# The trailing-pool map moved from the activations to the projection's weights

**Profile.** One profiled execution on the slowest core, in us unless ns is written; L12 is line 12 of the kernel. 1 busy time (PEld: TensorE's weight loads), 2 busy tenths in 40 slices (PEclk: granted clock), 3 DMA queues, 4 the chain that ended last, 5 costly groups with the idle time before them and its releaser, 6 DMA issues.

```text
span 2456.6 us, 49580 instructions; the slowest of 8 cores (2454.1 to 2456.6 us)
## 1 busy us (share of the span) xinstructions
PE 2374.9 (97%) x15872; PEld 1533.9 (62%) x15872; DVE 1834.7 (75%) x3646; ACT 1326.7 (54%) x2463; POOL 195.0 (8%) x365
## 2 busy tenths in 40 slices
PE   1999999999999999999999999999999999999997
PEld 0566666666666666666665666666666566666664
DVE  3788868996787877986678855887667885588756
ACT  4434546994433464896543333588534333468843
POOL 0110000000011000010001000000000100100000
PEclk9999999999999999999999999999999999999998
DMA  9737864672537774575493636345315264644413
GB/s 259 132 73 146 197 137 78 150 182 56 87 52 132 170 171 79 92 145 122 94 180 94 121 62 102 61 77 87 65 29 102 49 116 74 108 67 81 78 18 70
DMA packets 79437, 257.65 MB, mean 105 GB/s; under 512 B 9040, under 2 KB 21328, under 8 KB 79184
## 3 DMA queue, kind: packets, MB, share of 16 engines
q0 software_dynamic: 46944, 170.41, 42.3%
q1 hardware_dynamic: 32240, 84.07, 11.3%
HBM read 416.39 MB, written 8.46 MB: 173 GB/s over the span
## 4 chain that ended last, share of the span: by engine, by line
PE 87%; ACT 4%; DVE 4%; issue 3%; DMA 1%; SPq 1%; DVEq 0%; ACTq 0%
PE PS L490 87%; ACT segs L719 2%; DMA xT<-xs 1%; DVE segs L946 1%; SPq L1467 1%; ACT L719 1%; DVE xT L946 1%; DVE lns L943 0%; ACT xT L719 0%; DVE big L946 0%; ACT hT L719 0%; DVE xT L943 0%; ACT rows L907 0%; ACT lns L719 0%; DVEq L278 0%
## 5 line engine op out<-in xcount | busy, mean ns | idle before, releaser
L490 PE MATMUL PS<-hT,wsl 128*128 128x362 bf16 (+9 forms) x9312 | 1467.1, 312 | 55.9 <-ACT hT L719 43.4
L490 PEld LDWEIGHTS PS<-hT,wsl 128*128 128x128 bf16 x9312 | 902.8, 98 | 531.2 <-issue 67.5
L490 PE MATMUL PS<-big,wsl 128*128 128x298 bf16 (+6 forms) x3264 | 519.8, 311 | 0.0
L490 PEld LDWEIGHTS PS<-big,wsl 128*128 128x128 bf16 x3264 | 318.5, 98 | 163.5
L946 DVE SCALAR_TENSOR_TENSOR segs<-segs,vecs_s 128x362 f32<-128x362 f32 (+5 forms) x528 | 305.5, 579 | 37.5 <-ACT segs L719 4.4
L719 ACT ACTIVATE segs<-PS,vecs_s 128x364 f32<-128x364 f32 (+14 forms) x456 | 247.3, 542 | 139.0 <-PE PS L490 97.5
L719 ACT ACTIVATE segs<-segs,vecs_s 128x298 f32<-128x298 f32 (+5 forms) x528 | 295.5, 579 | 38.8 <-DVE segs L946 16.4
L719 ACT ACTIVATE segs<-PS,hb 128x362 f32<-128x362 f32 (+6 forms) x288 | 156.3, 549 | 289.9 <-PE PS L490 259.7
L946 DVE SCALAR_TENSOR_TENSOR big<-PS,vecs_s,segs 128x362 bf16<-128x362 f32 (+13 forms) x444 | 252.4, 577 | 77.3 <-PE PS L490 62.6
L1398 POOL DMA_DIRECT2D wsl<-wstream x274 | 147.7, 540 | 1735.0 <-PE PS L490 1649.5
L946 DVE SCALAR_TENSOR_TENSOR segs<-segs,PS 128x362 f32<-128x362 f32 (+6 forms) x288 | 147.8, 516 | 174.3 <-PE PS L490 129.5
(11 more groups left out here) (96 smaller groups left out, 1701.4 us busy)
## 6 DMA issues: line engine op xcount, KB each, us to landing
wsl<-wstream POOLq DMA_DIRECT2D x274, 512.0 KB, 8.3
rows<-wada SPq DMA_DIRECT2D x83, 512.0 KB, 7.0
rows<-wstream POOLq DMA_DIRECT2D x46, 512.0 KB, 7.6
big<-wada SPq DMA_DIRECT2D x13, 512.0 KB, 13.6
rows<-xs SPq DMA_DIRECT2D x8, 576.0 KB, 4.7
rows<-wpool SPq DMA_DIRECT2D x8, 512.0 KB, 14.5
xT<-xs SPq DMA_DIRECT2D x2, 1448.0 KB, 32.5
rows<-bv SPq DMA_DIRECT2D x4, 512.0 KB, 8.7
```

Of the source, the lines that this page charges most:

```text
L490: return p.e.matmul(out, lhsT, rhs, start=start, stop=stop)
```

**Old kernel.**

- median of 3 runs: 2457.53 us (2456.42 to 2457.99)
- profiled execution: time, span: 2458.13 us, 2456.6 us
- TensorE busy (matmul): 2374.9 us, 97% of the span, 15872 matmuls
- VectorE, ScalarE, GpSimd busy: 1834.7 (75%), 1326.7 (54%), 195.0 us (8%)
- chain that ended last: TensorE 87%, ScalarE 4%, VectorE 4%, issue 3%, DMA 1%
- TensorE's waits, ScalarE's `hT`: 43.4 us in 5 waits, the longest 38.6
- granted TensorE clock, cores: 0.994 to 0.996

**Computes.**

```python
ada = (c_act @ w_ada[l] + b_ada[l])[:, None, :]        # shift, scale, gate, twice
h = x * (1.0 + sc1) + sh1
z = h @ w_in[l] + b_in[l]                              # 9 x 1024 wide
zb, zc, zx, zu, zv, zp, zg = jnp.split(z, split_points, axis=-1)
y_a = (zb * causal_dwconv(zc * zx, conv_a[l])) @ w_a_out[l]
y_b = spatial_gating(...) @ w_b_out[l]
y_c = multiscale_pool(zp, w_pool[l], pool_scale[l])
#   four groups of 256 channels, windows 2, 4, 8, 16:
#   d = trailing_mean(zp[group]) - zp[group];  y_c[group] = (d @ w_pool[l, group]) * scale
g_a, g_b, g_c = jnp.split(jax.nn.sigmoid(zg), 3, axis=-1)
merged = g_a * y_a + g_b * y_b + g_c * y_c
x = layer_norm(ALPHA * x + gt1 * (merged @ w_o[l]), ...)
# second sub-layer: up-projection, depthwise convolution of width 3, gelu, down-projection
```

**Change tried.** The pool map is linear, and the trailing mean works on positions alone, so the map can stand ahead of the mean. The diff multiplies the input projection's pool columns by the scaled map on the chip (`fold`, with `fold_bias` for the bias), once for each layer while tile 0 passes; the product takes a weight place of its own, is stored to HBM, and is loaded back for tile 1 in place of the original slot. Branch 2 then has a gate projection and no product. Slots 3 and 4 of the very first stage are issued behind the landing of the second piece of the input (`x0_1`) rather than behind the last modulation row, as slot 5 was. Of the 24 modulation rows done beside layer 0's up-projection, the last 8 move to the down-projection. A few waits are renamed to match, and the host lays the pool columns out transposed.

```diff
-        for i in range(NPLAN):
+        items = [i for n in range(NPLAN) for i in ([n, ("F", PZ.index(n))] if run == 0 and n in PZ else [n])]
+        for i in items:
+            if isinstance(i, tuple):
+                p = min(allowed_mix, key=lambda q: stamp[q])
+                count += 1
+                stamp[p] = count
+                place[l, run, i] = p
+                before[l, run, i] = held.get(p)
+                held[p] = (l, run, i)
...
+        return ("pz", l, run, 2 * i[1] + 1, 2)
+    if run == 0 and i in PZ:
+        return ("fold", l, PZ.index(i), 3)
...
-                    p.wait_ge("w%d" % PLACE[l, run, i], l, run, i)
+                    if i not in PZ:
+                        p.wait_ge("w%d" % PLACE[l, run, i], l, run, i)
+                    elif run == 0:
+                        i = ("F", PZ.index(i))
+                        p.wait_ge("foldw", l, i[1], k // 2)
+                    else:
+                        p.wait_ge("wf", l, PZ.index(i))
...
+                def fold(jp):
+                    i = PZ[jp]
+                    w = slot(l, 0, i)
+                    for f in range(4):
+                        b, was = take(("fold", l, jp, f), ("foldw", l, jp, f))
+                        p.wait_ge(*was)
+                        p.wait_ge("w%d" % PLACE[l, 0, i], l, 0, i)
+                        p.wait_ge("wpl", l, 0, 2 * jp + 1)
+                        for r in range(2):
+                            for kc in range(2):
+                                at = kc * 1024 + (2 * f + r) * 128
+                                ins = mm(PS[:, b, r * 256:(r + 1) * 256], w[:, at:at + 128], wpl[:, 2 * jp + kc, :], kc == 0, kc == 1, 256)
+                        end(ins, "fold", l, jp, f)
+
+                def fold_bias():
+                    b, was = take(("fb", l), ("fbias", l))
+                    p.wait_ge(*was)
+                    p.wait_ge("wpl", l, 0, 3)
+                    p.wait_ge("derr", l)
+                    for c in range(8):
+                        for kc in range(2):
+                            at = 2 * (c // 2) + kc
+                            ins = mm(PS[:, b, c:c + 1], wpl[:, at, (c % 2) * 128:(c % 2 + 1) * 128], binb[:, l, at:at + 1], kc == 0, kc == 1, 1)
+                    end(ins, "fb", l)
+
                 for gg in range(8):
+                    if gg == 7 and run == 0:
+                        fold(PAIRS[0])
...
-                    else:
-                        b, was = take(("py",) + key, ("gy",) + key)
-                        p.wait_ge(*was)
-                        p.wait_ge("wpl", l, run, 7)
-                        p.wait_ge("dt", l, run, jp, s, 0)
-                        p.wait_ge("dt", l, run, jp, s, 1)
-                        d = segs[:, 5 + s, :].bitcast(BF16)
-                        for kc in range(2):
-                            ins = mm(PS[:, b, 0:hi - lo], wpl[:, 2 * jp + kc, jj * 128:(jj + 1) * 128], d[:, kc * 400:kc * 400 + hi - lo], kc == 0, kc == 1, hi - lo)
-                        end(ins, "py", *key)
-                        group_done()
-
+
+                if run == 0:
+                    fold_bias()
...
+                                if run == 0 and (jj, br) == (1, 1):
+                                    fold(jp - 1)
...
-            ks = [(l, k) for k in range(40, 48)] + ([(1, k) for k in range(16)] if l == 0 else [])
+            ks = [(l, k) for k in range(40, 48)]
             t0, t1 = T("ua", l, 0, 2, 0) + 6.0, T("ug", l, 0, 17, 2)
-            return [(k, t0 + (n + 0.5) * (t1 - t0) / len(ks)) for n, k in enumerate(ks)]
+            if l == 1:
+                return [(k, t0 + (n + 0.5) * (t1 - t0) / 8) for n, k in enumerate(ks)]
+            ts = [t0 + (n + 0.5) * (t1 - t0) / 16 for n in range(16)]
+            t0, t1 = T("dn", l, 0, 0, 0) + 2.0, T("dn", l, 0, 6, 1)
+            ts += [t0 + (n + 0.5) * (t1 - t0) / 8 for n in range(8)]
+            return list(zip(ks + [(1, k) for k in range(16)], ts))
...
-                act(rows[:, c % 2, at + e0:at + hi], bank("pz", l, run, c, s)[:, 0:hi - e0], AF.Identity, bias=V(l, V_BIN + 40 + c)).then_inc(*log.sig("q", l, run, c, s))
+                act(rows[:, c % 2, at + e0:at + hi], bank("pz", l, run, c, s)[:, 0:hi - e0], AF.Identity, bias=fb[:, l, c:c + 1]).then_inc(*log.sig("q", l, run, c, s))
+
+            def folded_weights(l, jp):
+                i = ("F", jp)
+                w = slot(l, 0, i).rearrange("p (c r m) -> p r c m", c=2, r=8)
+                for f in range(4):
+                    yield T("fold", l, jp, f) + 0.1
+                    if f == 0:
+                        was = BEFORE[l, 0, i]
+                        if was is not None:
+                            a.wait_ge(*slot_done(*was))
+                            if isinstance(was[2], tuple):
+                                a.wait_ge("fst", was[0], was[2][1])
+                    a.wait_ge("fold", l, jp, f)
+                    act(w[:, 2 * f:2 * f + 2], bank("fold", l, jp, f)[:, 0:512].rearrange("p (r c m) -> p r c m", r=2, c=2), AF.Identity).then_inc(*log.sig("foldw", l, jp, f))
...
-                    stt(th[:, 0:n], th[:, 0:n], 1.0, bank("py", *key)[:, 0:n], ALU.add, ALU.mult).then_inc(*log.sig("gy", *key))
+                    if br < 2:
+                        v.wait_ge("py", *key)
+                        got = bank("py", *key)[:, 0:n]
+                    else:
+                        v.wait_ge("dt", l, run, j // 2, s, j % 2)
+                        got = segs[:, 5 + s, :].bitcast(BF16)[:, (j % 2) * 400:(j % 2) * 400 + n]
+                    stt(th[:, 0:n], th[:, 0:n], 1.0, got, ALU.add, ALU.mult).then_inc(*log.sig("gy", *key))
...
-                chains += [bias_rows(l, run), pool_weights(l, run)]
+                chains += [bias_rows(l, run)] + ([pool_weights(l, run), folded_bias(l)] if run == 0 else [])
...
-                    g.wait_ge("ada0_13" if i < 3 else "ada0_15" if i < 5 else "x0_1" if i == 5 else "x0_2")
+                    g.wait_ge("ada0_13" if i < 3 else "x0_1" if i < 6 else "x0_2")
                 g.e.dma_start(out=slot(l, run, i), in_=wstream[l, i]).then_inc(*log.land("w%d" % p, l, run, i))
...
+                        if run == 1 and i in PZ:
+                            continue
...
+            def folded_store(l, jp):
+                yield T("pz", l, 0, 2 * jp, 0) + 0.5
+                d.wait_ge("foldw", l, jp, 3)
+                if jp != PAIRS[0]:
+                    d.wait_ge("fst", l, jp + 1)
+                d.e.dma_start(out=folded[4 * l + jp], in_=slot(l, 0, ("F", jp))).then_inc(*log.land("fst", l, jp))
+
+            def folded_load(l, jp):
+                was = BEFORE[l, 1, PZ[jp]]
+                yield T(*slot_done(*was)) + 0.1
+                d.wait_ge(*slot_done(*was))
+                if isinstance(was[2], tuple):
+                    d.wait_ge("fst", was[0], was[2][1])
+                d.wait_ge("fst", l, 0)
+                if jp != PAIRS[0]:
+                    d.wait_ge("wf", l, jp + 1)
+                d.e.dma_start(out=slot(l, 1, PZ[jp]), in_=folded[4 * l + jp]).then_inc(*log.land("wf", l, jp))
...
+        for jp in range(4):
+            w = mats["w_in"][l][:, 5120 + 256 * jp:5376 + 256 * jp]
+            wstream[l, PZ[jp]] = w.T.reshape(2, 128, D).transpose(1, 0, 2).reshape(128, SLOT)
```

More of the change, by code:

```diff
@@ L169, in norm_number @@
     return ORDER.index((l, run)) * 6 + (3 if kind == "f" else 0) + s
+PZ = [WHERE["w_in", 0, 40 + 2 * jp][0] for jp in range(4)]
 def slot_places():
@@ L200, in last_in_row @@
     at = ORDER.index((l, run))
-    mine = [k for k in PLACE if PLACE[k] == NW + r and ORDER.index(k[:2]) < at]
+    mine = [k for k in PLACE if PLACE[k] == NW + r and not isinstance(k[2], tuple) and ORDER.index(k[:2]) < at]
     return max(mine, key=lambda k: (ORDER.index(k[:2]), k[2])) if mine else None
 def slot_done(l, run, i):
+    if isinstance(i, tuple):
+        return ("pz", l, run, 2 * i[1] + 1, 2)
+    if run == 0 and i in PZ:
+        return ("fold", l, PZ.index(i), 3)
     kind = PLAN[i]
@@ L373, in build_program @@
         wstream = din("wstream", [DEPTH, NPLAN, 128, SLOT])
+        folded = nc.dram_tensor("folded", [DEPTH * 4, 128, SLOT], BF16, kind="Internal").ap()
         y = nc.dram_tensor("y", [128, 8, TOK_OUT], F32, kind="ExternalOutput").ap()
@@ L399, in build_program @@
         crow = sb("crow_s", [128, D], F32)
+        binb = sb("binb", [128, DEPTH, 8], BF16)
+        fb = sb("fb_s", [128, DEPTH, 8], F32)
         epsc = sb("epsc", [128, 1], F32)
@@ L672, in ada_times @@
                 ks = list(range(16, 40))
-                t0, t1 = T("py", l, 0, 2 * PAIRS[0], 2, 0), T("py", l, 0, 2 * PAIRS[-2] + 1, 2, 2) - 4.0
+                t0, t1 = T("gate", l, 0, 2 * PAIRS[0], 2, 0), T("gate", l, 0, 2 * PAIRS[-2] + 1, 2, 2) - 4.0
                 return [((l, k), t0 + (n + 0.5) * (t1 - t0) / len(ks)) for n, k in enumerate(ks)]
-            ks = [(l, k) for k in range(40, 48)] + ([(1, k) for k in range(16)] if l == 0 else [])
```

(66 more changed lines are left out.)

**Predicted.** TensorE was taken to bound the kernel where the change acts. Net matmuls 11, start 3, modulation rows 2, less 2 for new waits: 14 us less, 2443.5 us, with 2436 to 2451 in 8 cases of 10.

**Outcome.** Change in run time: -0.38%.

| | before | changed |
|---|---|---|
| median of all 7 runs of each | 2457.88 us | 2447.84 us |
| ratio, 95% interval | | 0.9962 (0.9951 to 0.9972) |
| profiled execution: time; spans of the cores | 2458.13 us; 2454.1 to 2456.6 us | 2447.08 us; 2440.1 to 2445.0 us |

The kernel became 10.0 us faster, 0.4%.

The account below looks back on a forecast made before the run.

Parts of the forecast that it names:

- The slower way that was feared: Folded product holds a weight place until stored, TensorE waits 3 us at eight folds, late slots cost 4; 2474 us; slower 0.06.
- The products: All stages with pool-map products: removing 192 matmuls at 147 ns each takes 28 us off TensorE and so off the time.
- 2 us of new small waits at the folds: At the folds: an allowance of 2 us for new small waits, set against the gains.
- The folds: Added on TensorE: 128 folding matmuls of 256 columns at 110 ns each, costing 14 us.
- The bias products: Added on TensorE: 32 one-column products at about a weight load each, costing 3 us.
- The start: First stage: sending slots 3 and 4 later brings the second input forward, gaining 3 of 5.7 us of TensorE's waits.
- The spread of the modulation rows: Layer 0's up-projection: moving a third of the rows away returns about 2 us of TensorE's idle.

**Why the prediction was right, and where its terms were not.**

The forecast was 2443.5 us (2436 to 2451), faster; the kernel took 2447.84, 10.0 us less than before. The main cause is the one foreseen: the products with the pool map left TensorE, which is busy without a gap in the stages that held most of them. Tile 1's two pool-branch stages became 6.15 and 5.91 us shorter, and with the fold alone, the first loads and the modulation rows put back, the kernel took 2452.52 us where the kernel before took 2460.43. Tile 0 loses 3 us: taking its 96 products away gave 12.2 us, and the folds with the bias products and a wait cost 15.3. The slower way that was feared, weight loads held up until the folded product is stored, did not come: TensorE waited 0.8 us or less for such loads on every core, though GpSimd, which issues them, waited some 50 us for the stores.

- *The products, 28 us off TensorE at 147 ns each, since what leaves TensorE leaves the time.* Of the 192, tile 1's 80 in the pool branches came to 12.1 us, 151 ns each. Tile 0's 80 come to 11.7 (its stages shrank by 0.4 in spite of 96 folds of 109 ns and the bias products). The 32 in the output-projection stages should have given 4.7 us and gave 0.5 by the medians, and nothing where the clock is alike (45.80 and 45.89 us in the first of them): there the step fails. VectorE is busy 41.2 of 45.9 us in that stage, and TensorE's waits for its merged rows rose from 5.2 to 12.6 us. Letting TensorE do more ahead of these rows cut those waits to 2.8 us and raised those for another result of VectorE from 2.7 to 11.7. So 24.3 us came, and what was missing was sized in the forecast as "2 us of new small waits at the folds". At the folds the waits came to 0.5 us; the others stand in the output projection, and are worth 4.
- *The folds, 14 us.* Right: 128 at 109 ns are 14.0, and with half of them left out the four stages that hold them became 7.0 us shorter.
- *The bias products, 3 us, by the length of a weight load.* Mis-sized: they start 25 ns after one another, 0.8 us for all 32. The Trainium skill, page "TensorE: Matmul & The Clock Gate", section "Back-to-back issue gap", gives about 25 ns as the least spacing and, at 2.4 GHz, 262 cycles for 256 columns, by estimate 109 ns; the trace agrees with both, at 25 and 109 ns and a granted clock of 1.00.
- *The start, 3 us gained by sending two weight slots behind the second input.* Wrong in sign. Slot 3 did arrive in time, at 59.5 us, and the second input landed 5.8 us earlier, so that the waits for it went. The step that failed is that nothing else stands behind the two slots. They were put in the way of the third input, which landed at 74.5 us instead of 68.9 (medians over the cores). ScalarE's program has its work on that piece ahead of the evictions that free TensorE's banks, and TensorE stood 6.2 us (median): the start became 2.1 us longer. The sign holds: with the new order, and nothing else changed in the start, it took 104.8, 105.3 and 106.8 us in three traces, with the old order 102.7, 103.0 and 103.8. With that work written later in ScalarE's program, the first spatial product came 4.9 us earlier than in the changed kernel and 2.7 earlier than in the kernel before, about the gain forecast (cores 4 to 7). Part of this is TensorE's clock, which fell to 1.2 GHz at that wait and now stays at 2.4. Issuing the third input 4.3 us earlier instead did not help: it landed only 0.6 us earlier, and a weight slot 7 us later. The Trainium skill, page "DMA: Bandwidth & Descriptors", section "Issuing engines are not separate DMA queues", says that transfers of all issuing engines run on the same 16 DMA engines and interleave; that run agrees, the piece issued from SyncE at 55.3 us and the slots issued from GpSimd at the same time delayed each other.
- *The spread of the modulation rows, 2 us for moving a third of them out of layer 0's up-projection.* Right in kind, too small. Layer 0's up- and down-projection shrank by 4.1 us, together with the output projection before it by 4.5; with the fold in both, spreading the rows took the kernel from 2452.52 to 2447.78 us. The forecast went by the idle of TensorE that the profile shows there, 3.8 us in 160, and took half. But the same 1216 matmuls took 185.7 us in layer 0 and 178.9 in layer 1, so that 6.8 us were there to gain. Not all of it showed as idle: with the rows in their old places each wait cost about 160 ns more than it showed, the length by which a matmul's record, 310 ns, outlasts the spacing of 150.
- *Not foreseen:* 2.0 us in the last stage. On the median core TensorE's last matmul came 10.4 us earlier (2429.9 for 2440.3), close to the 10.0 of the time. The last store took 6.0 to 6.9 us to land on the eight cores before, and 2.5 to 6.1 in the changed kernel, whose cores end their matmuls 4.6 us apart instead of 3.0. With the order of the first loads put back they end 2.5 us apart, and the last store takes 6.5 to 7.4; with the third input issued behind the second 6.6 apart, and 2.6 to 5.2. That the cores' last stores meet in memory fits this, but no run isolated it.

The sum over stages, by the median core: -9.0 for the fold with all its costs (forecast: -9), -4.1 for the rows, +2.1 for the start, -2.0 at the end and +0.5 elsewhere, -12.5 us; the slowest core of the two traces, which sets the time, gained 11.6, these two executions lie 11.1 apart, and the medians 10.0. That the fold's sum agrees is in part luck: the bias products were taken 2.2 us too dear and the waits 2.4 too cheap. Two other errors, the start by 5 us and the rows by 2, also stood against each other.

**What to carry to other kernels.**

Moving a linear map from activations to weights pays only where the folded weight is used more often than it costs to make: here it is made once for two tiles, the first tile loses 3 us by it, and the second gains 12. Removed matmuls were worth their time where TensorE had no idle, and next to nothing in a stage where VectorE was already busy for nine tenths. What a stage loses by waits is better read from its length, beside an equal stage without them, than from the idle time that the profile shows. And before a load is put behind another, look at which transfer it now travels beside, and at what stands behind that transfer's wait in the program of the engine that waits.

**What the runs showed of the hardware.**

A 128x128 weight load lasts 95 to 98 ns in its record, yet 16 bias products, each with weights of its own and one column, started 25 ns apart, at a granted clock of 1.00 (core 3: the 16 records together last 0.54 us, those of 16 folds 1.91):

```profile
203.16 1.91 PE L509 MATMUL PS<-wpl,wsl 128*128 128x256 bf16 x16
208.88 0.54 PE L509 MATMUL PS<-binb,wpl 128*128 128x1 bf16 x16
```

So the length of that record is no price of a small matmul.

An input of 1.2 MB that was issued 4.3 us earlier landed 0.6 us earlier, and a weight slot that shared its way landed 6.9 us later. The DMA engines are busy for 95% of the first 102 us (the kernel before, core 3; 93% of the first 104 in the run with that input issued earlier, core 7). In this start a new order of issue changed which transfers were late more than how late they were in all.

A wait of TensorE can cost more than its length. At the wait for the third input its clock fell from 2.4 to 1.2 GHz (granted clock 0.87 to 0.96 from 55 to 95 us on the eight cores); with ScalarE's work moved so that the wait went, it was 1.00 on all eight. The start lost 5.5 us of idle by that and 7.5 us in length.
